# Hybrid DFT and HGRN2 layer on 8 cores: the groups of modulation products one to a unit from the third unit on, and the stores of the normalised tiles two to a unit behind the sixth

## The chip, the cores and the metric

One Trainium2 chip. The kernel runs on its 8 NeuronCores at once; each core computes 256 of the 2048 latent tokens and repeats for itself what all of them need. The metric is the device time of the slowest core, in microseconds.

## The reference

One layer of a diffusion backbone. What matters for the change is the front of it: the latent tokens are layer-normalised, modulated with a shift and a scale that are two products of SiLU(c) with `w_ada`, and projected; a first branch takes a 2-D Fourier transform over all positions.

```python
pos = _sincos_2d(rows, GRID_W, D).astype(x.dtype)
xl = _layernorm(x + pos[None], ln_in_g, ln_in_b)
xc = _layernorm(ctx, ln_in_g, ln_in_b)
...
    mod_l = jnp.split((jax.nn.silu(c) @ w_ada[l] + b_ada[l])[:, None, :], N_MOD, axis=-1)
    mod_c = jnp.split(jax.nn.silu(c_ctx) @ w_ada[l] + b_ada[l], N_MOD, axis=-1)
    ...
    hl = _modulate(xl, mod_l[0], mod_l[1])
    pl = jnp.split(hl @ w_in[l] + b_in[l], PROJ_SPLITS, axis=-1)
    ol_h, _, _ = _hgrn_branch(pl[1], pl[2], pl[3], pl[4], pl[5], hgrn_norm_g[l], lb_f, lb_b, s_f, s_b)
    mix_l = _merge(pl[0], ol_h, pl[6], w_four_proj[l], w_hgrn_proj[l], w_out[l], b_out[l])
    xl = _layernorm(DEEPNORM_ALPHA * xl + mod_l[2] * mix_l, ln_post_g[l, 0], ln_post_b[l, 0])
    hl2 = _modulate(xl, mod_l[3], mod_l[4])
    xl = _layernorm(DEEPNORM_ALPHA * xl + mod_l[5] * _mlp(hl2, w_mlp1[l], b_mlp1[l], w_mlp2[l], b_mlp2[l]),
                    ln_post_g[l, 1], ln_post_b[l, 1])
```

## The kernel before, in words

`make_plan` (L64) writes out by hand one order of steps, and every engine walks through that same order doing its own part of each step. SyncE walks through the list of weight loads that goes with it. Nothing is scheduled by cost; the constants at the head of the file (L45 to L54) set where side work is put.

Opening. SyncE queues sixteen loads of 512 KB of x (L410), two DFT tables (L413), the small constants (L414), and then all weight loads in the order of the plan (L407). A position term is added by TensorE (L467) with VectorE, and by GpSimd (L1549); VectorE takes the statistics, ScalarE normalises each tile in place (L816). All sixteen tiles `xt` then stay in SBUF.

DFT units. Each of sixteen units, n = 0 to 15, needs its data made by VectorE (L1046), a rounded copy `high` by ScalarE (L807) and the rest `low` by VectorE (L1063). TensorE then issues 24 matmuls of 128x256 (`dft`, L469; the instructions are at L429 to L431), and ScalarE copies the result to `zt` (L910). Units 0 and 1 wait for nothing else. Before unit n the plan puts the groups k with `ADA_BEFORE[k] == n` (L99): group k is the product of one row block of SiLU(c) with columns of the shift and of the scale (`ada01`, L441; instruction L450), eight instructions in the trace, and takes two loads of 512 KB. These go round a ring of six buffers (`NADA`), so that the loads of group k+3 are issued when the matmuls of group k are done. The first group also waits for SiLU(c), which ScalarE computes at L897. After the last group ScalarE copies bank 2 to `crow` (step "crow", L903), and after unit 10 (`MODS_AT`) TensorE turns it (L459); VectorE makes the shift and scale columns (`first_mods`, L1101), and scales the spectrum.

Stores. A core's first two tiles are its own. The other fourteen go to a scratch tensor in HBM and come back later, two at a time, as other tokens' data. GpSimd stores them (`store`, L1537; L1539) in the DFT steps: from n = `STORE_FROM` on, one each, when `unit_mm` shows that unit n-1 is done. ScalarE waits for the first eight at n = 13 (L917) and for the last six after the last projection unit (L923). GpSimd waits for all fourteen before the first load back (L1573, L1542).

Behind the DFT units come four projection units over the spectrum (`u_proj`, L479), with the transposes of a core's own tokens between them (L517), then the projections, the recurrence over seven slots of other tokens, the gates, the output projection, and the MLP, all on TensorE with VectorE, ScalarE and GpSimd feeding it. Weights come through rings of few buffers: each load waits for the step that frees its buffer. In the trace every three-part product has lines L429 to L431.

Of the kernel before, what the change touches and what calls it, by code (L numbers as in the profile page):

```python
# [30 lines left out]
NT = OWN // P  # L31
# [7 lines left out]
NTT = T // P  # L39
# [7 lines left out]
DFT_AT = (5, 10)  # L47
CAST_AT = (6, 10)
LOWS_AT = (11, 15)
ADA_BEFORE = (0, 0, 2, 3, 5, 6, 7, 8)  # L50
MODS_AT = 10
STORE_FROM = 1
CTX_AT = 4
ACC_LATE = 2  # L54
C_U, C_Q, C_V, C_FF, C_FB, C_OG, C_G = 0, BR, 2 * BR, 3 * BR, 4 * BR, 5 * BR, 6 * BR
# [8 lines left out]
def make_plan(d):  # L64
# [3 lines left out]
    def step(kind, *args, take=()):  # L68
        plan.append((kind, args, [len(units) + i for i in range(len(take))]))
        units.extend(take)  # L70
# [4 lines left out]
    def ada(m, k):  # L75
        return d["w_ada"][k * P:(k + 1) * P, m * D:(m + 1) * D]
# [20 lines left out]
    for n in range(2 * KD):  # L97
        for k in range(KD):
            if ADA_BEFORE[k] == n:  # L99
                step("ada01", k, take=[("ada01", ada(m, k), None) for m in range(2)])  # L100
        step("dft", n, take=[("dft", None, "vector")])
        if n == ADA_BEFORE[-1]:
            step("crow")
# [130 lines left out]
def build_program(nc, d):  # L234
# [124 lines left out]
    def tile_of(i):  # L359
        return xt[:, ORDER[i], :] if i < NTT else xin[:, i - NTT, :]  # L360
# [4 lines left out]
    def x_of(src):  # L365

        return 0 if src == 0 else 1 + (src - 1) % 2

    def split_places(u):

        if ring.kind[u] == "res":
            n = ring.nth[u]
            return (w[:, 2 * n:2 * n + 2, :].rearrange("p k n -> p (k n)") for w in (wvh, wvl))
        return high[(ring.ring[u] - 1) % NHI][:], low[ring.slot[u]][:]
# [22 lines left out]
    with ctx, nc.Block() as block:  # L397
        @block.sync
        def _(sp):
            def load_unit(u):  # L400
                if ring.kind[u] != "dft":
                    if ring.before[u] is not None:
                        sp.wait_ge(*ring.freed[ring.before[u]])
                    elif ring.kind[u] == "ada01" and ring.nth[u] == 4:
                        sp.wait_ge(s["pos_mm"], NTT)
                        sp.wait_ge(s["added"], NTT)
                    sp.dma_start(raw[ring.slot[u]][:], units[u][1]).then_inc(s["ld_raw"][ring.slot[u]], 16)  # L407

            for i in range(NTT):
                sp.dma_start(xt[:, ORDER[i], :], d["x"][ORDER[i] * P:(ORDER[i] + 1) * P, :]).then_inc(s["ld_x"][i], 16)  # L410
                if i in DFT_AT:
                    par = DFT_AT.index(i)
                    sp.dma_start(dfr[par][:], d["dft"][par]).then_inc(s["ld_dft"][par], 16)  # L413
            sp.dma_start(small[:], d["small"]).then_inc(s["ld_small"], 16)  # L414
            for u in ring.order:
                load_unit(u)
            for t, ready in ((0, (s["zn0"], 3)), (1, (s["z2n"], 1))):
                sp.wait_ge(*ready)
                sp.dma_start(d["out"][t * P:(t + 1) * P, :], z[:, t, :]).then_inc(s["st_out"], 16)
            sp.wait_ge(s["st_out"], 16 * NT)  # L420
            sp.wait_ge(s["st_x"], 16 * KD)
            sp.wait_ge(s["st_x1"], 16 * (NTT - NT - KD))
            sp.wait_ge(s["st_res"], 32)
# [1097 lines left out]
        @block.gpsimd  # L1521
        def _(pool):
            done = [0]

            def split(upto):

                for u in range(done[0], upto):
                    if ring.low_on[u] == "gpsimd":
                        pool.wait_ge(s["high_s"], ring.split[u])
                        hi, lo = split_places(u)  # L1530
                        nc.gpsimd.tensor_tensor(lo, raw[ring.slot[u]][:], hi.bitcast(F32), ALU.subtract).then_inc(s["low_gpsimd"], 1)  # L1531
                done[0] = max(done[0], upto)

            def minus(out, full, hi, sem_):
                nc.gpsimd.tensor_tensor(out, full, hi.bitcast(F32), ALU.subtract).then_inc(sem_, 1)  # L1535

            def store(t):  # L1537
                pool.wait_ge(s["normed"], NTT)
                pool.dma_start(xn[(t - NT) * P:(t - NT + 1) * P, :], xt[:, t, :]).then_inc(s["st_x" if t < NT + KD else "st_x1"], 16)  # L1539

            def load_slot(j):
                pool.dma_start(xin[:], xn[j * OWN:(j + 1) * OWN, :].rearrange("(t p) n -> p t n", p=P)).then_inc(s["ld_xin"], 16)  # L1542

            pool.dma_start(posc[:], d["pos_col"]).then_inc(s["ld_posc"], 16)
            pool.wait_ge(s["ld_posc"], 16)
            for i in range(NTT):
                cols = tile_of(i)[:, BR:D]
                pool.wait_ge(s["ld_x"][i], 16)
                nc.gpsimd.tensor_tensor(cols, cols, posc[:], ALU.add).then_inc(s["added"], 1)  # L1549
                if i in LOWS_AT:  # L1550
                    par = LOWS_AT.index(i)
                    cs = slice(par * 256, par * 256 + 256)
                    pool.wait_ge(s["dft_hi"], 2 * par + 2)
                    minus(dfl[:, :, cs], dfr[par][:], dfh[:, :, cs], s["dft_lo"])
            pool.dma_start(xin[:], d["ctx"].rearrange("(t p) n -> p t n", p=P)).then_inc(s["ld_ctx"], 16)
            pool.dma_start(bv[:], d["b_v"].partition_broadcast(P)).then_inc(s["ld_bv"], 16)
            for i, (kind, a, take) in enumerate(plan):
                split(ring.upto[i])
                if kind == "dft" and 0 <= a[0] - STORE_FROM < NTT - NT:
                    pool.wait_ge(s["unit_mm"], a[0])  # L1560
                    store(NT + a[0] - STORE_FROM)
                elif kind == "group":
                    pool.wait_ge(s["four_hi"], 1)
                    minus(fl[:], ft[:], fh[:], s["four_lo"])
                elif kind == "T":
                    src, c = a
                    b = x_of(src)
                    pool.wait_ge(s["x_hi"], 2 * src + c + 1)
                    cs = slice(4 * c, 4 * c + 4)
                    minus(xl[b][:, cs, :], xf[b][:, cs, :], xh[b][:, cs, :], s["x_lo"])  # L1570
                    if c == 1 and 1 <= src <= NSLOT:
                        if src == 1:
                            pool.wait_ge(s["st_x"], 16 * KD)  # L1573
                            pool.wait_ge(s["st_x1"], 16 * (NTT - NT - KD))
                        load_slot(src - 1)
                elif kind == "mod" and a[0] < 2:
                    pool.wait_ge(s["mod_ev"], a[0] + 1)
                    pool.dma_start(res[a[0]:a[0] + 1, :], mrow[0:1, :]).then_inc(s["st_res"], 16)
                elif kind == "strip" and a[0] == 1:
                    pool.wait_ge(s["v_mm"], NT * (NSLOT + 2))  # L1580
                    pool.dma_start(mask[:], d["masks"]).then_inc(s["ld_mask"], 16)
                elif kind == "hgrn":
                    n = a[0]
                    pool.wait_ge(s["y_hi"], n + 1)
                    cs = slice(2 * n, 2 * n + 2)
                    minus(yl[:, cs, :], gates[:, cs, :], yh[:, cs, :], s["y_lo"])
                elif kind == "mlp1":
                    n = a[0]
                    pool.wait_ge(s["g_hi"], n + 1)
                    minus(gl[n % 4][:], mr[n % 4][:], gh[n % 4][:], s["g_lo"])  # L1590

            pool.wait_ge(s["zn0"], 1)
            pool.wait_ge(s["ld_rows3"], 4 * 16)
            nc.gpsimd.tensor_tensor(z[:, 0, :], z[:, 0, :], rows[2][:], ALU.mult).then_inc(s["zn0"], 1)
            pool.wait_ge(s["zn0"], 2)
            nc.gpsimd.tensor_tensor(z[:, 0, :], z[:, 0, :], rows[4][:], ALU.add).then_inc(s["zn0"], 1)
# [106 lines left out]
```

## Time and profile before

| what | value |
|---|---|
| median of 2 runs | 793.2 us (792.04 and 794.36) |
| the profiled execution, its own time | 792.3 us |
| its span, first to last instruction of the slowest core (core 3) | 790.5 us |
| spans of the 8 cores | 781.3 to 790.5 us |
| TensorE matmuls busy | 720.0 us, 91% of the span |
| VectorE, ScalarE, GpSimd busy | 503.1, 374.7, 250.0 us |

The profile is that of core 3. Busy times of the engines overlap. The profiled execution's own time is 1.8 us longer than its span: what lies around the first and the last instruction. It stands 0.9 us under the median.

### The profile page before, as it was taken

What the parts mean: (1) busy time and instruction counts of PE and PEld (TensorE: products, weight loads), DVE (VectorE), ACT (ScalarE), POOL (GpSimd) and SP (SyncE); (2) the same over time, 40 slices, a digit from 0 to 9 for tenths busy, and PEclk for the clock granted to TensorE, in tenths of its full rate; (3) what the DMA queues carried; (4) which work ended last, traced back from release to release, by engine and by line L of the source; (5) the groups of instructions that cost most, each with busy time, mean ns of one, the idle gap of its engine ahead of it and who ended that gap; (6) DMA issues with size and microseconds to landing.
All of it is one profiled execution on the core that took longest, in us unless ns stands there. A gap on an engine that the chain in (4) does not pass through costs nothing. (4 is left out here: it accounts for less than half of the span.)

```text
span 790.5 us, 11281 instructions; the slowest of 8 cores (781.3 to 790.5 us)
## 1 busy us (share of the span) xinstructions
PE 720.0 (91%) x4520; PEld 631.8 (80%) x4520; DVE 503.1 (64%) x669; ACT 374.7 (47%) x554; POOL 250.0 (32%) x152
## 2 busy tenths in 40 slices
PE   6839999999999999999899889998869999999992
PEld 2228988878889799898799889898649999999982
DVE  4988784365276686589878698635794634343437
ACT  1765466633244444343416254444327565656560
POOL 4641114411111211211215236424523433233322
PEclk9999999999999999999999899999988999999997
DMA  9979563667146556545323344428636655555541
GB/s 277 328 257 300 203 214 107 214 209 215 55 161 214 160 160 225 176 133 182 96 96 129 90 129 135 133 80 259 240 113 214 189 188 188 187 188 188 188 150 53
DMA packets 37683, 138.77 MB, mean 176 GB/s; under 512 B 4160, under 2 KB 4160, under 8 KB 37344
## 3 DMA queue, kind: packets, MB, share of 16 engines
q1 hardware_dynamic: 31248, 114.65, 46.0%
q0 software_dynamic: 4560, 16.79, 5.9%
q10 hardware_dynamic: 1824, 6.62, 2.8%
q8 instruction: 36, 0.59, 0.3%
q14 instruction: 15, 0.12, 0.1%
HBM read 129.65 MB, written 8.40 MB: 175 GB/s over the span
## 5 line engine op out<-in xcount | busy, mean ns | idle before, releaser
L1063 DVE TENSOR_TENSOR low<-raw,high 128x1024 fp32r<-128x1024 f32 x118 | 168.4, 1429 | 172.3 <-ACT high L807 170.7
L429 PE MATMUL bank<-xs,high 128*128 128x256 f32 (+1 forms) x736 | 220.2, 299 | 4.5 <-DVE low L1063 3.6
L431 PE MATMUL bank<-xs,low 128*128 128x256 f32 (+1 forms) x736 | 216.6, 294 | 0.0
L430 PE MATMUL bank<-xs,high 128*128 128x256 f32 (+1 forms) x736 | 216.6, 294 | 0.0
L807 ACT CAST high<-raw 128x1024 fp32r<-128x1024 f32 x160 | 167.6, 1048 | 78.2 <-PE bank L431 46.5
L429 PEld LDWEIGHTS bank<-xs,high 128*128 128x128 f32 x736 | 142.7, 194 | 9.9 <-DVE low L1063 4.6
L1531 POOL TENSOR_TENSOR low<-raw,high 128x1024 fp32r<-128x1024 f32 x42 | 109.3, 2608 | 122.7 <-ACT high L807 122.6
L430 PEld LDWEIGHTS bank<-xs,high 128*128 128x128 f32 x736 | 142.7, 194 | 3.8 <-issue 0.2
L431 PEld LDWEIGHTS bank<-xs,low 128*128 128x128 f32 x736 | 142.3, 193 | 2.5
L1535 POOL TENSOR_TENSOR xs<-xf,xs 128x1024 fp32r<-128x1024 f32 x18 | 46.8, 2601 | 178.4 <-ACT xs L834 178.4
L1535 POOL TENSOR_TENSOR gl<-mr,gh 128x256 fp32r<-128x256 f32 x32 | 24.9, 777 | 105.6 <-ACT gh L877 105.6
L429 PE MATMUL bank<-wvh,xs 128*128 128x512 f32 x144 | 57.4, 398 | 0.0
L431 PE MATMUL bank<-wvh,xs 128*128 128x512 f32 x144 | 56.2, 390 | 0.0
L430 PE MATMUL bank<-wvl,xs 128*128 128x512 f32 x144 | 56.1, 389 | 0.0
L429 PE MATMUL bank<-high,gh 128*128 128x512 f32 x128 | 50.3, 393 | 0.9 <-DVE low L1063 0.9
L430 PE MATMUL bank<-low,gh 128*128 128x512 f32 x128 | 50.2, 392 | 0.0
L830 ACT ACTIVATE xf<-bank,shift,scale 128x256 f32<-128x256 f32 x72 | 34.8, 568 | 32.4 <-PE bank L517 32.4
L431 PE MATMUL bank<-high,gl 128*128 128x512 f32 x128 | 49.8, 389 | 0.0
L873 ACT ACTIVATE mr<-bank,small 128x256 f32<-128x256 f32 x32 | 15.3, 477 | 52.6 <-PE bank L431 52.6
L429 PE MATMUL bank<-dfh,high 128*128 128x256 f32 x128 | 37.4, 292 | 0.8 <-DVE low L1063 0.7
L1225 DVE SCALAR_TENSOR_TENSOR acc<-raw,sil,acc 128x1024 f32<-128x1024 f32 x28 | 35.8, 1278 | 3.1 <-DMA raw<-in_w_ada 2.9
L430 PE MATMUL bank<-dfl,high 128*128 128x256 f32 x128 | 36.3, 284 | 0.0
(234 smaller groups left out, 1259.5 us busy)
## 6 DMA issues: line engine op xcount, KB each, us to landing
raw<-in_w SPq DMA_DIRECT2D x64, 512.0 KB, 4.4
raw<-in_w_ada SPq DMA_DIRECT2D x48, 512.0 KB, 6.0
raw<-in_w_later SPq DMA_DIRECT2D x20, 512.0 KB, 5.5
xt<-in_x SPq DMA_DIRECT2D x16, 512.0 KB, 16.8
raw<-in_wg SPq DMA_DIRECT2D x16, 512.0 KB, 3.5
scratch_xn<-xt POOLq DMA_DIRECT2D x14, 512.0 KB, 6.6
xin<-scratch_xn POOLq DMA_DIRECT2D x7, 1024.0 KB, 6.4
raw<-in_w_slot SPq DMA_DIRECT2D x12, 512.0 KB, 6.5
```

Source lines behind the costliest of these rows:

```text
L429: nc.tensor.matmul(out, w[0], x[0], start=first, stop=False)
L430: nc.tensor.matmul(out, w[0], x[1], start=False, stop=False)
L431: return nc.tensor.matmul(out, w[1], x[0], start=False, stop=last)
L807: nc.scalar.copy(dst, raw[ring.slot[u]][:]).then_inc(s["high_s"], 1)
L830: last = nc.scalar.activation(xf[b][:, k, :], bank[f % 2][:, i * 256:i * 256 + 256], ACT.Identity, bias=shift[:, who, k:k + 1], scale=scal ...
L873: nc.scalar.activation(r[:], bank[n % 2][:, 0:OWN], ACT.Relu, bias=b1[:, n:n + 1]).then_inc(s["m1_ev"], 1)
L1063: nc.vector.tensor_tensor(lo, raw[ring.slot[u]][:], hi.bitcast(F32), ALU.subtract).then_inc(s["low_vector"], 1)
L1225: nc.vector.scalar_tensor_tensor(acc[:], r[:], sil[:, k, 0:1], acc[:], ALU.mult, ALU.add).then_inc(s["acc_done"], 1)
L1531: nc.gpsimd.tensor_tensor(lo, raw[ring.slot[u]][:], hi.bitcast(F32), ALU.subtract).then_inc(s["low_gpsimd"], 1)
L1535: nc.gpsimd.tensor_tensor(out, full, hi.bitcast(F32), ALU.subtract).then_inc(sem_, 1)
```

## The change

Three edits. The groups of modulation products stood before units 0, 0, 2, 3, 5, 6, 7 and 8; now they stand before units 2 to 9, one each. The step "crow", which follows the last group, so comes after unit 9 where it came after unit 8; the turn of it stays behind unit 10. The stores began in the step of unit 1 with one to a step, up to unit 14; now they begin in the step of unit 5 with two to a step, up to unit 11. No instruction is added or left out, and the loads keep their order.

```diff
-ADA_BEFORE = (0, 0, 2, 3, 5, 6, 7, 8)
+ADA_BEFORE = (2, 3, 4, 5, 6, 7, 8, 9)
 MODS_AT = 10
-STORE_FROM = 1
+STORE_FROM = 5
@@ -1556,9 +1556,10 @@
-                if kind == "dft" and 0 <= a[0] - STORE_FROM < NTT - NT:
+                if kind == "dft" and 0 <= a[0] - STORE_FROM < (NTT - NT) // 2:
                     pool.wait_ge(s["unit_mm"], a[0])
-                    store(NT + a[0] - STORE_FROM)
+                    for t in range(2):
+                        store(NT + 2 * (a[0] - STORE_FROM) + t)
```

## Rows read from the trace of the kernel before

**Rows 1.** Cores: span and mean granted TensorE clock.

```profile
core 0: 782.0 us, clock 0.978
core 1: 787.9 us, clock 0.978
...
core 3: 790.5 us, clock 0.976
```

**Rows 2.** Windows of core 3: busy us of each engine, granted clock, DMA share, GB/s.

```profile
56.00:112.00 56.00, 54.75 (x439) 48.37 (x440) 46.64 (x72) 29.33 (x43) 7.48 (x14) 1.00 0.78 260
112.00:200.00 88.00, 86.70 (x406) 72.00 (x405) 44.92 (x48) 46.17 (x73) 24.57 (x11) 1.00 0.56 174
```

**Rows 3.** Timeline of TensorE: start us, us, line, operation, count, idle time before and releaser.

```profile
52.16 3.64 PE L450 MATMUL bank<-raw,sil 128*32 128x512 f32 x16 [16.28 <-ACT sil L897]
55.73 0.58 PE L429 MATMUL bank<-dfh,high 128*128 128x256 f32 x1
56.11 0.42 PE L430 MATMUL bank<-dfl,high 128*128 128x256 f32 x1
56.33 0.40 PE L431 MATMUL bank<-dfh,low 128*128 128x256 f32 x1
56.54 0.30 PE L429 MATMUL bank<-dfh,high 128*128 128x256 f32 x1
56.68 0.28 PE L430 MATMUL bank<-dfl,high 128*128 128x256 f32 x1
56.80 0.28 PE L431 MATMUL bank<-dfh,low 128*128 128x256 f32 x1
...
62.04 1.06 PE L450 MATMUL bank<-raw,sil 128*32 128x512 f32 x8
...
66.10 1.06 PE L450 MATMUL bank<-raw,sil 128*32 128x512 f32 x8
...
73.04 1.06 PE L450 MATMUL bank<-raw,sil 128*32 128x512 f32 x8
...
85.22 1.07 PE L450 MATMUL bank<-raw,sil 128*32 128x512 f32 x8
...
94.95 0.60 PE L459 MATMUL bank<-small,crow 128*128 128x128 f32 x4
```

**Rows 4.** Timeline of VectorE around the first unit.

```profile
50.69 2.48 DVE L1046 SCALAR_TENSOR_TENSOR raw<-xt,small 128x1024 f32<-128x1024 f32 x2 [1.92 <-ACT xt L816]
53.09 1.23 DVE L1063 TENSOR_TENSOR low<-raw,high 128x1024 fp32r<-128x1024 f32 x1
```

**Rows 5.** Timeline of TensorE, its idle times between 56 and 200 us.

```profile
108.08 0.35 PE L429 MATMUL bank<-dfh,high 128*128 128x256 f32 x1 [0.72 <-DVE low L1063]
111.64 1.09 PE L517 MATMUL bank<-small,xt 128*128 128x128 f32 x8 [0.46 <-ACT zt L910]
...
174.71 0.50 PE L429 MATMUL bank<-xs,high 128*128 128x512 f32 x1 [1.29 <-DVE low L1063]
```

**Rows 6.** Timeline of ScalarE, the copy to `crow`.

```profile
89.66 0.59 ACT L903 COPY crow<-bank 128x512 f32<-128x512 f32 x1
```

**Rows 7.** Line L407, loads of the last pair of `w_ada` before 80 us; and their landing.

```profile
L407 SPq DMA_DIRECT2D raw<-in_w_ada x2: 328/461/594, 74.1 to 74.5; - x2
...
DMA to landing us min/median/max: 8.4/9.3/10.2
```

**Rows 8.** DMA queues from 60 to 84 us: q1 SyncE's, q0 GpSimd's; packets, MB, share.

```profile
q1 hardware_dynamic: 1100, 3.99, 56.0%
q0 software_dynamic: 965, 3.54, 39.9%
...
scratch_xn<-xt POOLq DMA_DIRECT2D x7, 512.0 KB, 7.7
raw<-in_w_ada SPq DMA_DIRECT2D x6, 512.0 KB, 9.9
```

**Rows 9.** DMA queues from 82 to 84 us.

```profile
q0 software_dynamic: 171, 0.63, 76.9%
q1 hardware_dynamic: 26, 0.09, 10.6%
```

**Rows 10.** Timeline of GpSimd behind the opening.

```profile
77.46 0.53 POOL L1539 DMA_DIRECT2D scratch_xn<-xt  x1 [3.53 <-PE bank L431]
...
104.48 0.54 POOL L1539 DMA_DIRECT2D scratch_xn<-xt  x1 [2.34 <-PE bank L431]
116.78 2.38 POOL L1535 TENSOR_TENSOR xs<-xf,xs 128x1024 fp32r<-128x1024 f32 x1 [11.77 <-ACT xs L834]
```

**Rows 11.** Line L1539, the stores of 92 to 96 us, with SyncE's queue empty.

```profile
L1539 POOL DMA_DIRECT2D scratch_xn<-xt x2: 532/532/532, 92.5 to 95.4; - x2
...
DMA to landing us min/median/max: 3.1/3.1/3.1
```

## The prediction

> **What bounds the kernel now.** I read the cores first, since the metric is the slowest of them. Core 3 ends it at 790.5 us of span, core 1 comes next at 787.9, and others are near 782 [rows 1]. The early part is alike on all of them, and the change is made there alike, so what it does to core 3 should move the metric by the same amount. All sums below are for core 3.
>
> Then the windows that hold the DFT units and what follows. Of the 56 us from 56 to 112 TensorE's matmuls fill 54.75, of the 88 us after that 86.70, at a granted clock of 1.00, while VectorE, ScalarE and the DMA engines all have room [rows 2]. The timeline of TensorE's idle times says the same more sharply: between 56 and 200 us there are three gaps, 0.72, 0.46 and 1.29 us [rows 5]. So from the first DFT unit on TensorE sets the pace, and whatever is put into its queue there delays all that follows. Ahead of it is different: TensorE stood idle for 16.28 us until 52.16, waiting for SiLU(c) from ScalarE [rows 3].
>
> The timeline of TensorE also gives the prices. From one group of modulation products to the next it is 62.04 to 66.10, 4.06 us for a group and one unit; from 66.10 to 73.04, 6.94 us for a group and two units [rows 3]. The difference, 2.88 us, is one unit, and a group in a full queue is 4.06 - 2.88 = 1.18 us.
>
> **Part one, the groups.** Before the change two groups run ahead of unit 0, from 52.16 to 55.73. Unit 0 can't start much sooner than that without them: its `low` is made by VectorE from 53.09 for 1.23 us, so it is ready at 54.32, and VectorE is busy without a break from 50.69 [rows 4]. So of the 3.57 us that the two groups take, 2.16 us lie beside VectorE's work, and only 55.73 - 54.32 = 1.4 us are on the path. That cover is lost after the change.
>
> *What is gained.* Unit 0 starts at 54.37 (54.32 and 0.05 us for the semaphore) in place of 55.73.
>
> *What the slow start takes back.* TensorE comes out of a long idle time at half its pace. The starts of the first 128x256 matmuls lie 0.22 and 0.21 us apart (256 columns in that time is the 1.2 GHz level) and from 56.54 on 0.14 and then 0.12 us (the 2.4 GHz level and a little more), though the granted clock reads 1.00 there [rows 3]. Between 52.16 and 56.54, 4.38 us, TensorE so did 2.19 us of full-pace work, and now the modulation products bear nearly all of that. After the change units 0 and 1 bear it. I take the loss to be the same 2.19 us. Units 0 and 1 take 62.04 - 55.73 = 6.31 us before, of which 0.95 us is for four matmuls that take 0.48 at full pace; at full pace throughout, the two units take 5.84 us. After: 54.37 + 5.84 + 2.19 = 62.4 us for the start of the first group, against 62.04 before. That is +0.36 us. From below, no loss to the slow pace: 60.2, which is -1.8 us. From above, all 48 matmuls at 0.22 us: 54.4 + 10.6 = 65.0, which is +3.0 us. I take +0.36 since it carries over the stretch that the rows show.
>
> *What is added.* Eight groups then stand among units 2 to 9, where there were six. Two more at 1.18 us are +2.36 us, on the path, as TensorE has no idle time there to take them up [rows 2, 5]. At the turn of `crow` behind unit 10 the shift is 0.36 + 2.36 = +2.7 us.
>
> *What moves with it at no cost.* The copy to `crow` now comes after unit 9, one unit ahead of its use; the copy takes 0.59 us [rows 6], and the 2.88 us of unit 10 cover it. If that cover were gone, it would cost those 0.6 us. VectorE's work on the modulation columns starts when TensorE has turned them, and so shifts with TensorE; the gaps of 0.72 and 0.46 us lie in the tail of this chain and I keep them [rows 5].
>
> **Part two, the loads of the groups.** The loads of group k+3 leave when group k is done, and so what counts is the lead. After the change every group is three units ahead of the one that reuses its buffers: 3 x 4.06 - 1.1 = 11.1 us from issue to need. With the first group at 62.4 the last pair is issued at 79.7 and needed at 90.8. Before the change the last pair was issued at 74.1 and 74.5, its second load landed 10.2 us later, at 84.7, and the last group started at 85.22 [rows 3, 7]: on time with 0.5 us to spare. No load is late before; the lead is used up nearly whole.
>
> Here the stores come in. **Part three:** GpSimd's fourteen issues are the same 0.53 us each, and behind the last of them it has nothing until 116.78 [rows 10], so issuing two at a time costs GpSimd nothing; they end sooner (about 99 us in place of 105). Nobody waits for a store until unit 13, about 107 us after the change. What they do is share the DMA engines with SyncE's loads. Before, from 60 to 84 us, seven stores and six loads were issued, both queues had work nearly all the time, and q1 moved 3.99 MB against q0's 3.54 MB: 166 and 148 GB/s [rows 8]. Landing took 7.7 us for a store (middle value) in that stretch, against 3.1 us for one alone [rows 8, 11]. After the change there is no store until about 75 us, so the pairs for groups 3, 4 and 5, issued until 71.6, have the engines to themselves. Then two stores leave every 4.06 us, which is 1.05 MB against SyncE's 1.05 MB in the same time: 516 GB/s are asked for and 314 were had [rows 8]. From there on both queues are always full.
>
> With the shares of rows 8 a pair (1.05 MB) takes 6.3 us. The pair for group 6 leaves at 75.7, has about 1 us to its first byte, is through at 83.0, and is needed at 86.8: in time. The last pair follows at once, 83.0 + 6.3 = 89.3, with 1.3 us for the tail of a landing 90.6, and is needed at 90.8. In time by 0.2 us, so 0 is added. This is the least certain term. From above: if stores always went first, four pairs of stores (4.2 MB) and two pairs of loads (2.1 MB) would have to pass from 76.5 at 314 GB/s, 20 us and 1.3: 97.9, or 7.1 us late. For that end speaks the stretch from 82 to 84 us, in which q0 moved 0.63 MB and q1 0.09 [rows 9]; against it that the sums over 24 us came out the other way, and I take these, as the longer stretch. From below the term is nil: a pair that comes early wins nothing, since TensorE isn't waiting for it.
>
> A rule of the Trainium skill bears on this: "DMA: Bandwidth & Descriptors", section "Queues, rings and completion order", says that each DMA engine takes turns between the queues that have work for it, a packet at a time. By that, the depth of the store queue does not matter, the sum stays at +2.7 us, and only the 2 us of rows 9 stand against it; by rows 9 taken as the rule it would be up to +9.8 us. By that rule, the shares of rows 8 (53 to 47) agree.
>
> What would wait behind a late load: TensorE's whole queue, unit n and all that follows, as the wait stands ahead of the group's matmuls. GpSimd's next stores wait for units, so they are held back too, which limits the damage.
>
> **The sum.** 792.3 + 0.36 + 2.36 + 0 = 795.0 us for the profiled execution's own time. The median of the runs is 0.9 us above that execution, so 793.2 + 2.7 = 795.9 us is the forecast.
>
> **The rivals.**
>
> *A, late loads.* The stores get 60% of the DMA engines, q1 126 GB/s, and a pair takes 8.3 us. The pair for group 6 is still in time (75.7 + 1 + 8.3 + 1.3 = 86.3 against 86.8), the last lands at 94.6 against 90.8, and TensorE waits 3.8 us ahead of the last group: 799.7 us. For it: the 0.5 us to spare of before, with half as many stores. Against it: three pairs pass before the first store. The point from which it decides is a share of about 48% for the stores, and rows 8 have 47%.
>
> *B, no slower than before: the later path gives it back.* The stores end some 6 us sooner, the DMA engines are freer when the projection weights come, and TensorE's three gaps (0.72 + 0.46 + 1.29 = 2.47 us) [rows 5] close. 795.9 - 2.5 = 793.4, no change from 793.2. For it: all three end on work that hangs on other engines or a load. Against it: each is released by VectorE or ScalarE in a chain that starts from TensorE's own results, and then shifts with it. It decides only if all three close.
>
> *C, the slow pace is not paid again.* Units 0 and 1 run at full pace from 54.4: shift -1.8 + 2.4 = +0.6, 793.8 us. For it: the granted clock of 1.00. Against it: the starts in rows 3.
>
> **How the numbers follow.** Forecast 0.55; A 0.23, with its tail up to 803.0; B 0.08; C 0.10; 0.04 for what I haven't seen, such as another core being the last by a dip of its clock. The range is 792.6 to 801.0: from just under B and C (the two runs of before differ by 2.3 us, so 1 us is allowed for that) to past A's price, but short of the stores always going first. Two per cent, 15.9 us, is about what a measurement of this kernel can tell from no change, and no case reaches it: faster by more 0.01, within 0.98, slower by more 0.01.
>
> **What would show it.** In the profile of the changed kernel: the first instruction of TensorE after its idle time is a DFT matmul near 54.4 us, released by VectorE, with starts 0.22 us apart until roughly 58 to 59; the first group near 62.4; eight groups 4.06 us apart; the turn of `crow` near 97.7, where it was at 94.95 [rows 3]; the last pair of loads landing close to 11 us after issue. Wrong in part two: an idle time of TensorE ahead of a group, released by a DMA. Wrong in part one: a first group near 60, or a step between groups that isn't 4.06 us. Wrong altogether: the shift is there at 98 us and gone by 200.

## The result, and the profile after

The changed kernel is slower by 0.39%: the ratio to the kernel before is 1.0039, with a 95% interval of 1.0027 to 1.0051, which is 3.1 us (2.1 to 4.1) on some 794 us. The forecast was +2.7 us. By the bound of 2% it is "same".

The profiled execution took 796.4 us, and core 4 is the last here, not core 3:

```profile
core 0: 793.9 us, clock 0.976
core 1: 786.8 us, clock 0.982
core 2: 782.3 us, clock 0.983
core 3: 790.1 us, clock 0.978
core 4: 794.6 us, clock 0.979
```

Which core is last, and by how much, changes from execution to execution: in the first six runs of the changed kernel it is core 4, 3, 6, 4, 5 and 7. So a few us can't be read from one core's span. I read them where the change is made, on all eight cores, from the start of unit 0's `low` part on VectorE (the first thing that the change leaves alone) to the turn of `crow` behind unit 10. Both starts stand in the timelines of VectorE and TensorE.

Of core 4 of the changed kernel, the windows that answer to [rows 2]:

```profile
56.00:112.00 56.00, 55.31 (x425) 47.32 (x426) 43.41 (x69) 26.69 (x38) 7.41 (x14) 1.00 0.75 249
112.00:200.00 88.00, 85.76 (x410) 71.43 (x409) 49.18 (x51) 47.23 (x73) 22.30 (x11) 1.00 0.53 173
```

TensorE is as full as before; it has more to do there. The timelines of VectorE and of TensorE at its start, which answer to [rows 4] and [rows 3]:

```profile
52.26 2.48 DVE L1046 SCALAR_TENSOR_TENSOR raw<-xt,small 128x1024 f32<-128x1024 f32 x2 [1.92 <-ACT xt L816]
54.66 1.22 DVE L1063 TENSOR_TENSOR low<-raw,high 128x1024 fp32r<-128x1024 f32 x1
```

```profile
56.03 0.55 PE L429 MATMUL bank<-dfh,high 128*128 128x256 f32 x1 [18.57 <-DVE low L1063]
56.38 0.42 PE L430 MATMUL bank<-dfl,high 128*128 128x256 f32 x1
56.60 0.42 PE L431 MATMUL bank<-dfh,low 128*128 128x256 f32 x1
56.81 0.41 PE L429 MATMUL bank<-dfh,high 128*128 128x256 f32 x1
...
60.87 0.36 PE L430 MATMUL bank<-dfl,high 128*128 128x256 f32 x1
61.06 0.28 PE L431 MATMUL bank<-dfh,low 128*128 128x256 f32 x1
61.19 0.28 PE L429 MATMUL bank<-dfh,high 128*128 128x256 f32 x1
...
64.14 1.06 PE L450 MATMUL bank<-raw,sil 128*32 128x512 f32 x8
...
68.20 1.06 PE L450 MATMUL bank<-raw,sil 128*32 128x512 f32 x8
...
84.44 1.06 PE L450 MATMUL bank<-raw,sil 128*32 128x512 f32 x8
...
88.72 1.06 PE L450 MATMUL bank<-raw,sil 128*32 128x512 f32 x8
...
93.29 1.06 PE L450 MATMUL bank<-raw,sil 128*32 128x512 f32 x8 [0.44 <-DMA raw<-in_w_ada]
```

Three things are to be seen. Unit 0 is now the first work after the idle time, released by VectorE, and its matmuls start 0.21 us apart until 60.87 and 0.12 us apart from 61.19 on: the half pace that the groups bore before. The groups stand 4.06 us apart, as forecast. And ahead of the last two the step is longer, 4.28 and 4.57 us: their loads are late (of the pair for the seventh group the second load left at 77.8 us and landed 10.8 us later, at 88.6). The last pair on this core and the queues from 78 to 92 us, which answer to [rows 7] and [rows 8]:

```profile
L407 SPq DMA_DIRECT2D raw<-in_w_ada x2: 328/565/802, 81.5 to 81.8; - x2
...
DMA to landing us min/median/max: 9.2/10.3/11.3
```

```profile
q1 hardware_dynamic: 687, 2.49, 52.7%
q0 software_dynamic: 671, 2.47, 44.0%
```

The second load left at 81.8 and landed 11.3 us later, at 93.1, and TensorE went on at 93.29. The two queues moved the same number of bytes. But the pace was not even, and the end of the load was slow. The windows of core 4, and its queues from 92 to 93 us:

```profile
80.00:81.00 1.00, 1.00 (x12) 0.41 (x11) 1.00 (x2) 0.51 (x2) 0.25 (x1) 1.00 0.88 115
81.00:82.00 1.00, 1.00 (x12) 0.62 (x6) 1.00 (x2) 0.81 (x1) 0.81 (x2) 1.00 0.55 152
...
83.00:84.00 1.00, 1.00 (x11) 1.00 (x10) 1.00 (x2) 0.00 (x0) 0.00 (x0) 1.00 1.03 418
```

```profile
q0 software_dynamic: 110, 0.40, 98.8%
q1 hardware_dynamic: 5, 0.00, 1.2%
```

The DMA engines moved 115 and 152 GB/s in two of these stretches and 418 in the third. In the last microsecond before the landing q1 had five packets left, while the stores had nearly all of the rest.

Taken over the eight cores (means, each worked out from the starts of the instructions):

| us | before | after | difference |
|---|---|---|---|
| start of unit 0's `low` to the first group behind unit 1 | 8.71 | 9.18 | +0.47 |
| from there to the turn of `crow` | 32.92 | 35.86 | +2.94 |
| both: `low` of unit 0 to the turn of `crow` | 41.63 (41.10 to 42.19) | 45.04 (44.44 to 45.49) | +3.41 |
| turn of `crow` to the first state product (L578) | 115.31 | 115.15 | -0.16 |

The ranges of the third row don't touch. Of the 2.94, 2.36 are the two groups, at the price that the prediction read from the kernel before, and the other 0.58 the late loads; a run below without late loads bears this out. Nothing is given back in the 115 us that follow.

### The profile page after: what moved, and what is told of

Read it like the earlier page. It is cut to its first block and busy times, and to the rows that moved or that the text cites. A ratio compares the mean times of both kernels' runs of the same rounds, so it can differ in the third digit from the quotient of the medians.

```text
span 794.6 us, 11274 instructions; the slowest of 8 cores (782.3 to 794.6 us)
## 1 busy us (share of the span) xinstructions
PE 719.9 (91%) x4520; PEld 632.6 (80%) x4520; DVE 504.1 (63%) x669; ACT 374.3 (47%) x554; POOL 249.9 (31%) x152
## 5 line engine op out<-in xcount | busy, mean ns | idle before, releaser
L429 PEld LDWEIGHTS bank<-dfh,high 128*128 128x128 f32 x128 | 25.5, 199 | 28.0 <-issue 21.2
```

The lines of the kernel that those rows point to most:

```text
L429: nc.tensor.matmul(out, w[0], x[0], start=first, stop=False)
```

## The experiments

Each was timed beside the kernel before on the same chip; the ratio is to that kernel, and two experiments are compared through it. "Crow time" is the mean over the eight cores of the third row of the table above.

**The groups alone.** The kernel before with one edit:

```diff
-ADA_BEFORE = (0, 0, 2, 3, 5, 6, 7, 8)
+ADA_BEFORE = (2, 3, 4, 5, 6, 7, 8, 9)
```

> The groups moved as in the change, the stores left as they were (one to a unit from unit 1). Measured over the 8 cores from the start of unit 0's low part on VectorE to the turn of crow, the kernel before takes 41.6 us (mean), the changed one 45.0. My theory (TensorE pays for the two groups, and the stores leave room for the loads): the stores now run beside all five pairs of loads; a pair then passes in 5.7 to 6.3 us and one is needed every 4.06, so the last two pairs come late by 2 to 3.5 us in all: 46 to 48 us, and a total 4.5 to 6.5 us above the kernel before. Rival (the doubled stores are what makes the loads of the change late): no late loads here, 44.5 us, total 2.8 us above the kernel before, and under the changed kernel.

Measured: crow time 46.5 us (44.6 to 48.5), ratio 1.0037 (0.9998 to 1.0076). Core 6, the last one, in the timeline of TensorE:

```profile
75.18 1.07 PE L450 MATMUL bank<-raw,sil 128*32 128x512 f32 x8
...
81.18 1.06 PE L450 MATMUL bank<-raw,sil 128*32 128x512 f32 x8 [1.87 <-DMA raw<-in_w_ada]
...
86.90 1.07 PE L450 MATMUL bank<-raw,sil 128*32 128x512 f32 x8 [1.60 <-DMA raw<-in_w_ada]
...
91.70 1.06 PE L450 MATMUL bank<-raw,sil 128*32 128x512 f32 x8 [0.66 <-DMA raw<-in_w_ada]
```

Its queues from 60 to 96 us:

```profile
raw<-in_w_ada SPq DMA_DIRECT2D x10, 512.0 KB, 12.5
scratch_xn<-xt POOLq DMA_DIRECT2D x8, 512.0 KB, 8.8
```

All ten loads leave beside the stores and take 12.5 us in the middle, over the 11.1 us of the lead, and three groups wait, 4.1 us in all on this core. The rival, that the doubled stores make the loads late, is out: with the old stores they are later still. The two edits belong together: the later stores leave room for the moved groups. The total does not tell it: its middle value is 2.9 us above the kernel before, under the 4.5 to 6.5 that I expected and near the rival's 2.8, but its interval reaches from nothing to 6 us. The crow time decides, with waits for loads on all eight cores.

**The stores alone.** The changed kernel with the old `ADA_BEFORE`.

```diff
-ADA_BEFORE = (2, 3, 4, 5, 6, 7, 8, 9)
+ADA_BEFORE = (0, 0, 2, 3, 5, 6, 7, 8)
```

> The stores as in the change (two to a unit behind the sixth), the groups where they were. My theory: nobody waits for a store, and the last pair of loads leaves as the stores begin, so it lands sooner than the 8.4 to 10.2 us of before; no idle time of TensorE, 41.6 us from the low part of unit 0 to the turn of crow, total equal to the kernel before within 0.7 us. Rival (the doubled stores cost by themselves, through the DMA engines or a wait of ScalarE on them at unit 13): 42.2 us or more, or an idle time before 112 us that before does not have, total 1 us or more above it.

Measured: crow time 41.9 us (41.4 to 42.4), ratio 0.9989 (0.9942 to 1.0035). From 56 to 112 us TensorE waited on the last core for nothing but VectorE's 0.7 us, which stands in [rows 5] as well, and on no core for a load. The 0.3 us over the kernel before all lie ahead of the first group behind unit 1, where the edit only takes stores away; from that group to the turn of `crow` it takes 32.91 us, against 32.92 before. The last pair of loads landed sooner, as expected, after 5.8 and 8.1 us on the last core. So up to the turn of `crow` the stores cost nothing by themselves. The total can't show it: its interval is some 4 us wide on either side.

**The stores behind the last loads.** The changed kernel with

```diff
-STORE_FROM = 5
+STORE_FROM = 8
```

> The change, but with the stores two to a unit from unit 8 on, behind the last pair of loads. My theory: the 0.6 us that the last one or two groups wait for their loads goes, 44.5 us from the low part of unit 0 to the turn of crow against 45.0 in the changed kernel, total 2.5 us above the kernel before. Rival (the late loads don't come from the stores but from six buffers and a lead of 11.1 us): the last group still waits about 0.5 us, 45.0 us, total as the changed kernel.

Measured: crow time 44.4 us, no wait for a load of `w_ada` on any core; ratio 1.0041 (1.0009 to 1.0073). From the first group behind unit 1 to the turn of `crow` it takes 35.27 us, which is 32.92 + 2.36 almost to the digit. So the 0.6 us do come from the stores. But the total did not fall, and the stretch from the turn of `crow` to the first state product grew from 115.2 to 116.7 us, on two cores to over 120. The expectation missed this. Core 7, ScalarE's timeline:

```profile
112.74 1.05 ACT L920 CAST zh<-zt 128x1024 fp32r<-128x1024 f32 x1
117.64 1.04 ACT L807 CAST high<-raw 128x1024 fp32r<-128x1024 f32 x1 [3.85 <-DMA raw<-in_wu]
118.59 0.36 ACT L910 COPY zt<-bank 128x256 f32<-128x256 f32 x1
```

TensorE's behind it:

```profile
119.01 1.61 PE L517 MATMUL bank<-small,xt 128*128 128x128 f32 x8 [2.75 <-ACT zt L910]
```

and its loads of `wu`, which left at 103.5 and 106.4 us:

```profile
L407 SPq DMA_DIRECT2D raw<-in_wu x2: 328/328/328, 103.5 to 106.4; - x2
DMA to landing us min/median/max: 6.2/8.7/11.2
```

The stores are now issued until 110.6 us, beside the projection weights; one of these takes 11.2 us, ScalarE waits 3.85 us for it with the copy of unit 15 queued behind, and TensorE waits 2.75 us for that copy, where it waited 0.46 before [rows 5]. In the changed kernel ScalarE waits for no load of `wu` here on any core. Its stores lie between two sets of loads, and a shift either way meets one.

**A throwaway group ahead of unit 0.** The changed kernel, with this ahead of `dft(0)` on TensorE:

```diff
+                    if a[0] == 0:
+                        pe.wait_ge(s["silu_s"], 1)
+                        for m, v in enumerate([v for v, k in enumerate(ring.kind) if k == "ada01"][:2]):
+                            pe.wait_ge(*ring.ready[v])
+                            for j in range(2):
+                                g = 32 * (2 * m + j)
+                                nc.tensor.matmul(bank[2][g:g + 32, :], sil[:, 0, :], raw[ring.slot[v]][:, j * 512:(j + 1) * 512],
+                                                 start=True, stop=True)
```

> The change, with one throwaway group (four products of 128x32 by 128x512 into bank 2, written over later by the first real group) ahead of unit 0, in TensorE's idle time. The result is unchanged. My theory (units 0 and 1 bear the half pace that the groups bore before): TensorE works from 2.2 us before unit 0 can start, so units 0 and 1 see some 2 us less of the slow stretch and gain about 1 us: first real group 8.1 us behind the start of unit 0's low part in place of 9.2, 44.0 us to the turn of crow in place of 45.0, total 1 us under the changed kernel. Rival (the slow pace is not what holds units 0 and 1): no gain, 45.0 us.

Measured: the first real group 8.46 us behind the start of `low` in place of 9.18, a gain of 0.7; crow time 44.75 us, a gain of only 0.3, as TensorE's idle time for loads grew from 0.44 to 0.88 us in the mean (core 7 waited 2.4 us); ratio 1.0006 (0.9948 to 1.0064), which decides nothing. Units 0 and 1 do bear the slow start, but what they save is partly spent waiting. Why the waits grew isn't shown: the steps between the groups, and so the lead of the loads, are the same by the plan.

**TensorE kept awake in the kernel before.**

```diff
+WARM = 55
...
                 if k == 0:
+                    for _ in range(WARM):
+                        nc.tensor.matmul(bank[0][:, 0:P], ones[:], ones[:], start=True, stop=True)
                     pe.wait_ge(s["silu_s"], 1)
```

> The kernel before, with 55 extra products of ones by ones (128x128, into bank 0, read by nobody) in TensorE's idle time between the position terms and the first group. The result is unchanged. My theory: TensorE comes to the first group at full pace, so the two groups take 2.4 us in place of 3.6 and units 0 and 1 lose nothing: 40.0 us from the start of unit 0's low part to the turn of crow in place of 41.6, total 1.6 us under the kernel before. Rival (the extra work costs granted clock later, in the stretch from 300 to 600 us, or delays the position terms): the 1.6 us are there at the turn of crow and lost later, total equal to before or above it.

Measured: crow time 41.0 us, ratio 0.9991 (0.9977 to 1.0005). Some cores show what was expected, some do not. Core 4 in TensorE's timeline:

```profile
52.36 1.92 PE L453 MATMUL bank<-raw,sil 128*32 128x512 f32 x16 [1.81 <-ACT sil L900]
54.67 0.36 PE L430 MATMUL bank<-dfh,high 128*128 128x256 f32 x1 [0.39 <-DVE low L1066]
```

and core 0:

```profile
52.70 3.32 PE L453 MATMUL bank<-raw,sil 128*32 128x512 f32 x16 [3.21 <-ACT sil L900]
```

After 1.81 us of idling the two groups take 1.92 us, at full pace, and that core's crow time is 40.2 us, 1.4 us under the mean of the kernel before, where I had expected 1.6. Cores 3, 5 and 6 show the same start: on these four the first group behind unit 1 comes 7.28 or 7.29 us behind the start of `low`, in place of 8.71. On core 0, after 3.21 us, the two groups take 3.32 us, and its crow time is 41.2. So the price of the slow start is shown on four cores. On the other four the groups took 2.49 to 3.48 us, and core 2 waited 1.2 us for a load besides. That the fixed number of extra products ended too early there is my reading.

**SiLU early, four groups ahead of unit 0.** The kernel before with

```diff
-ADA_BEFORE = (0, 0, 2, 3, 5, 6, 7, 8)
+ADA_BEFORE = (0, 0, 0, 0, 2, 3, 4, 6)
...
+                if i == 1:
+                    sp.dma_start(small[:, 0:2 * KD], d["small"][:, 0:2 * KD]).then_inc(s["ld_cc"], 16)
...
             act.wait_ge(s["cons"], 1)
+            act.wait_ge(s["ld_cc"], 16)
+            act.wait_ge(s["sil0"], 1)
+            nc.scalar.activation(sil[:, :, 0:2], cc[:], ACT.Silu).then_inc(s["silu_s"], 1)
```

(the old place of the activation is taken out, and the rest of `small` is loaded where it was).

> The opposite of the change: SiLU(c) is computed by ScalarE before the first tile (its 16 columns of the constants are loaded by a DMA of their own behind the first tile of x), and four groups run ahead of unit 0 in TensorE's idle time, the others before units 2, 3, 4 and 6. Stores as in the kernel before. My theory (a group costs 1.18 us in TensorE's full queue and nothing in its idle time): unit 0 starts 0.05 us behind its low part, four groups fewer stand behind it than in the change and two fewer than in the kernel before, so 39.7 us from the low part of unit 0 to the turn of crow against 41.6 before, down to 37.8 if the groups ahead also bring TensorE to full pace; total 1.9 to 3.8 us under the kernel before. Rival (the loads of the fourth group come too late for the idle time): TensorE waits on a load of w_ada ahead of unit 0 and unit 0 is late, 41.6 us or more.

Measured: crow time 42.5 us, ratio 1.0010 (0.9994 to 1.0026). The rival holds. Core 1 in TensorE's timeline:

```profile
50.15 1.93 PE L452 MATMUL bank<-raw,sil 128*32 128x512 f32 x8 [2.52 <-DMA raw<-in_w_ada]
54.41 1.93 PE L452 MATMUL bank<-raw,sil 128*32 128x512 f32 x8 [2.33 <-DMA raw<-in_w_ada]
...
67.89 1.06 PE L452 MATMUL bank<-raw,sil 128*32 128x512 f32 x8 [0.72 <-DMA raw<-in_w_ada]
...
73.87 1.06 PE L452 MATMUL bank<-raw,sil 128*32 128x512 f32 x8 [1.84 <-DMA raw<-in_w_ada]
```

The fourth group comes when unit 0 should start, and the groups among the units wait 2.6 us more. TensorE's idle time is free for groups only as far as the loads have come.

**SiLU early, the groups where they were.** The same edits, but `ADA_BEFORE` of the kernel before.

> The kernel before with SiLU(c) early as in the last kernel, and the groups where they were (two ahead of unit 0). My theory: both groups now run near 42 us, long before unit 0, and TensorE idles again until unit 0, which it starts at half pace like the change: start 1.4 us sooner, slow start borne by units 0 and 1, 42.0 us from the low part of unit 0 to the turn of crow against 41.6 before; total 0 to 0.5 us above the kernel before. Rival (only the 1.4 us by which the two groups overran matter): 40.3 us, total 1.3 us under it.

Measured: crow time 42.1 us (forecast 42.0), ratio 0.9992 (0.9979 to 1.0005). Core 0, the last one, in TensorE's timeline:

```profile
55.56 0.55 PE L431 MATMUL bank<-dfh,high 128*128 128x256 f32 x1 [8.45 <-DVE low L1066]
```

Unit 0 starts behind 8.45 us of idling and 1.4 us behind the start of its `low`, where it was 2.6 us on core 3 of the kernel before; the slow start takes that back. This is the change's term of +0.36 us by itself, without the two groups, and it comes out at +0.5.

**The same with the way cleared for the loads.** Four groups ahead again, and

```diff
+ADA_BEFORE = (0, 0, 0, 0, 2, 4, 6, 8)
+STORE_FROM = 5
...
+                if kind == "dft" and a[0] == 1:
+                    pool.wait_ge(s["unit_mm"], 1)
+                    pool.dma_start(xin[:], d["ctx"].rearrange("(t p) n -> p t n", p=P)).then_inc(s["ld_ctx"], 16)
+                    pool.dma_start(bv[:], d["b_v"].partition_broadcast(P)).then_inc(s["ld_bv"], 16)
```

in place of these two loads ahead of the units, and the stores two to a unit as in the change.

> SiLU(c) early and four groups ahead of unit 0 as in e6_early_silu, the other groups before units 2, 4, 6 and 8, but the DMA engines kept clear for the loads of w_ada: the load of the context tokens and of the value bias leaves after unit 0, and the stores are those of the change (two to a unit behind the sixth). My theory (a group costs 1.18 us in the full queue and nothing in the idle time, as long as its loads are there): no wait for a load among the units, unit 0 starts 1.3 us behind the start of its low part, 39.7 us from that start to the turn of crow at half pace, against 41.6 in the kernel before and 42.5 in e6: total 1.9 us under the kernel before. Rival (the loads can't come faster whatever else runs): idle times of TensorE released by loads of w_ada remain, 42 us or more.

Measured: crow time 40.6 us, ratio 0.9979 (0.9963 to 0.9995): faster than the kernel before by 1.7 us (0.4 to 2.9). It was not timed beside the changed kernel, but the intervals of the two ratios don't touch. No wait for a load is left among the units, but the fourth group still comes late, at 54.21 us on core 4:

```profile
49.67 1.94 PE L456 MATMUL bank<-raw,sil 128*32 128x512 f32 x8 [1.27 <-DMA raw<-in_w_ada]
54.21 1.94 PE L456 MATMUL bank<-raw,sil 128*32 128x512 f32 x8 [2.60 <-DMA raw<-in_w_ada]
```

Core 4 is the best of them, at 39.55 us. On cores 1, 3, 5 and 7 the fourth group comes at 55.9 to 57.0 us and the crow time is 40.9 to 41.5; on the others it comes at 54.2 to 54.7 and the crow time is 39.6 to 40.4. So I put the 0.9 us by which the mean missed the forecast of 39.7 down to that; three groups ahead were not tried. From the experiment with four groups before, this one differs in three things, the places of the later groups, the two loads and the stores, and no run parts them.

**And kept awake.** 20 extra products ahead of the first group, 8 ahead of the third.

```diff
+AWAKE = (20, 0, 8)
...
+                if k < len(AWAKE):
+                    for _ in range(AWAKE[k]):
+                        nc.tensor.matmul(bank[0][:, 0:P], ones[:], ones[:], start=True, stop=True)
```

> The kernel of e8_early_and_clear with 20 extra products of ones by ones ahead of the first group and 8 ahead of the third, in TensorE's idle time, so that it does not idle for more than about 2 us before unit 0. The result is unchanged. My theory (the half pace of units 0 and 1 costs 2 us and can be avoided): units 0 and 1 run at full pace, 37.8 us to the turn of crow, total 3.8 us under the kernel before. Rival (some idle times are still long enough, or the extra products delay a group): the same as e8, 39.7 us.

Measured: crow time 40.7 us, ratio 0.9976 (0.9940 to 1.0013), the same as without. On two cores the crow time is 37.8 and 38.0 us, as forecast; on the other six it is 40.9 to 42.5, as the fourth group or the pace was lost. Not settled: whether extra products placed by the moment and not by number would bring all cores to 37.8.

## Why the prediction was right, and where it was not

*Unit 0 starts when VectorE has its `low`, 1.4 us sooner.* It held: 1.37 us behind the start of `low` on core 4, forecast 1.28, and the idle time of 18.57 us ends on that line. In the mean of the eight cores the gain is 1.15 us, as unit 0 started 2.52 us behind `low` before, and not the 2.64 of core 3.

*The slow start takes it back, +0.36 us.* Measured +0.47 over eight cores. The slow stretch lasted until 61.0 us on core 4, 5.0 us long, where 4.38 was taken, but core 4 is one of the slower: in the mean units 0 and 1 took 7.81 us in place of the 5.84 of full pace, a loss of 1.97 us where 2.19 was taken. So the 0.47 is a smaller gain and a smaller loss than forecast, and its nearness to 0.36 is in part luck. The throwaway group (8.46 against 9.18), four cores of the kernel kept awake (-1.4 us) and the kernel with SiLU early (+0.5 us) each show it from another side. Rival C, which left this out, is wrong.

*Two more groups, +2.36 us.* It held to the step: 4.06 us from group to group, and 32.92 + 2.36 = 35.28 of the 35.86 us. With the stores behind the last loads, and so without late loads, the stretch took 35.27.

*The loads come in time, +0.* This is the step that missed. The eight cores lost 0.58 us in the mean, from nothing on core 2 to 1.2 us on core 3. The term that was mis-sized is the time from the issue of the last pair to its landing: 10.9 us were forecast (79.7 to 90.6) and 11.5 measured in the mean, 11.0 on core 2 and 12.1 on core 3. A sum whose end lies as close to its deadline as the spread of its terms is a small cost, not zero.

Inside that time several terms were off, and not all the same way. The stores had half of the bytes and not 47%; with that alone the prediction's sum gives 6.7 us for a pair, a landing at 91.4, and 0.6 us late. But the pace was not its steady 314 GB/s either: on core 4 it was 115 and 152 GB/s from 80 to 82 us and 418 from 83 to 84, and from 78 to 92 us 354 in the mean. The 1 us to the first byte and the 1.3 us of the tail stand in no row that the prediction shows. For the first pair after the idle stretch q1 moved its first packets 0.7 to 1.8 us after the issue, depending on the core. What slowed the engines from 80 to 82 us no run shows, and so which of these terms made the 0.6 us stays open. That the stores are behind it is shown, since without them beside the loads it is gone.

Rival A had the late loads, but neither its share of 60% for the stores nor its price of 3.8 us, six times too much. The trace agrees with the rule from the Trainium skill's "DMA: Bandwidth & Descriptors", "Queues, rings and completion order", that a DMA engine takes turns between its queues: 2.49 against 2.47 MB. It doesn't prove it, as each queue was asked for the same bytes in each step. The 2 us of [rows 9] that spoke against the rule were the end of the last load, which landed at 84.7: there q1 had few packets left, as from 92 to 93 us in the changed kernel.

*The stores cost nothing by themselves.* Shown by the kernel with the stores alone, up to the turn of `crow`. What the prediction didn't say is that without them the moved groups would have cost some 1.5 us more (46.5 against 45.0 us).

*Nobody gives it back.* 115.31 us before and 115.15 after from the turn of `crow` to the first state product: rival B is wrong. The gaps of 0.72 and 0.46 us are still there on core 4 of the changed kernel, at 113.28 and 116.85 us, and one of 1.05 us at 179.66.

The sum of the parts is 0.47 + 2.36 + 0.58 = 3.4 us, inside the 2.1 to 4.1 us of the measured total.

## What to carry to other kernels

Work that stands in an engine's unavoidable idle time is free as far as it fits in, and the same work costs its full price in that engine's full queue; before moving it, look which of the two it stands in. When a load's buffers come free only so many steps ahead, moving its consumers moves the load too, and then the other traffic of that stretch has to move with it. Read an effect of a few us at the place where it arises, on all cores, not in the span of the slowest.

## What the runs showed that I had not expected

TensorE's pace after a short idle time is not a matter of that time's length alone. In the kernel kept awake, 1.81 us of idling left it at full pace and 3.21 us did not; but in the last kernel core 0 shows this:

```profile
43.59 1.06 PE L456 MATMUL bank<-raw,sil 128*32 128x512 f32 x8 [2.10 <-DMA raw<-in_w_ada]
46.07 1.94 PE L456 MATMUL bank<-raw,sil 128*32 128x512 f32 x8 [1.42 <-DMA raw<-in_w_ada]
```

A group takes 1.06 us, the 2.4 GHz level, behind 2.10 us of idling, and the next one 1.94 us, the 1.2 GHz level, behind 1.42 us, and the granted clock of that core reads 0.90 from 42 to 46 us and 0.50 from 46 to 50:

```profile
42.00:46.00 4.00, 1.06 (x8) 0.19 (x8) 3.93 (x16) 3.32 (x6) 3.62 (x2) 0.90 1.02 338
46.00:50.00 4.00, 3.93 (x17) 2.29 (x18) 1.01 (x10) 3.83 (x6) 1.23 (x1) 0.50 0.99 337
```

The second group had idled less, but the first idle time lay just 1.06 us of work before it. Here the granted clock shows the fall; in the opening of the kernel before it read 1.00 beside matmuls at half pace, so I went by the starts of the matmuls throughout.
